# A transformer layer on eight cores: its first stage in quarters of the features, and the order of the first weight requests

### What does this kernel compute?

```python
c_act = jax.nn.silu(c)
mod = c_act @ w_ada[layer] + b_ada[layer]
shift1, scale1, gate1, shift2, scale2, gate2 = [m[:, None, :] for m in jnp.split(mod, N_MOD, axis=-1)]
h = _layernorm(x) * (1.0 + scale1) + shift1
mix = _token_mixer(h, w_in[layer], rel_bias[layer], attn_norm_g[layer],
                   lower_bounds[layer], gnorm_g[layer], w_o[layer])
x = _layernorm(ALPHA * x + gate1 * mix, ln1_g[layer], ln1_b[layer])
h = _layernorm(x) * (1.0 + scale2) + shift2
x = _layernorm(ALPHA * x + gate2 * _swiglu(h, w_ffn_in[layer], w_ffn_out[layer]),
               ln2_g[layer], ln2_b[layer])
```

### What was edited?

- For q = 0 to 3, TensorE multiplies blocks q and 4 + q of w_ada's eight, VectorE adds the bias for that quarter (`mod_quarter`), and TensorE transposes quarter q of all eight tiles. ScalarE evicts even tiles, VectorE odd tiles, through one PSUM bank each. The 1.0 of the scale goes into the bias once.
- Blocks are asked for in the order 0, 4, 1, 5, 2, 6, 3, 7; two more buffers (adaY, adaZ) hold some of them, so the first five are asked for without a wait. History weights of groups 0 and 1 follow; group 0 waits for block 0's use and group 1 for block 6's.
- The F half of the history weights gets a semaphore of its own; F units wait for it, I units for the other half.
- In group 0 the four F units come first and then the eight I units, with no transposes between them. `T1` comes after the first I unit.

```diff
     three, two = (0, 1, 2), (0, 1)
-    for gr in range(4):
+    put((0, 1, 2, 3, 4), [("F", 0, tg, hh) for tg in range(2) for hh in range(2)] + [("I", 0, 0)])
+    put(three, [("I", 0, T) for T in range(1, 8)])
+    for gr in range(1, 4):
         put(three, [("F", gr, 0, 0), ("F", gr, 0, 1)] + [("I", gr, T) for T in range(4)])
         put(three, [("F", gr, 1, 0), ("F", gr, 1, 1)] + [("I", gr, T) for T in range(4, 8)])
-        if gr > 0:
-            put(three, [("A", 7 + gr)])
+        put(three, [("A", 7 + gr)])
...
+    adaY = sb("adaY", W, [128, 16, 512], BF16)
+    adaZ = sb("adaZ", W + 16 * KB, [128, 16, 512], BF16)
...
-    ADA_SLOT = {i: (i + 1) % 3 for i in range(8)}
+
+    ADA_SLOT = {0: 0, 4: 1, 1: 2, 6: 1}
 
     def ada_slot(nb):
         return ADA_SLOT[nb] if nb < 8 else (1 if nb == 19 else 2)
 
     def ada_place(nb):
 
-        return (adaX, adaX_in) if nb >= 20 else (slot16[ada_slot(nb)], w16_in[ada_slot(nb)])
+        if nb >= 20:
+            return adaX, adaX_in
+        if nb in (5, 3):
+            return adaY, adaY_in
+        if nb in (2, 7):
+            return adaZ, adaZ_in
+        return slot16[ada_slot(nb)], w16_in[ada_slot(nb)]
...
-            if 3 <= nb < 8:
-                after("A", nb - 3)
+            if nb in (6, 3, 7):
+                after("A", {6: 4, 3: 5, 7: 2}[nb])
...
         def load_hist(gr):
             if gr < 2:
-                after("A", 5 + gr)
+                after("A", (0, 6)[gr])
             else:
                 after("I", gr - 2, 7)
             i = gr % 2
-            load(w16_in[i], slot16[i], 0, 256, w_in_v, C_F + gr * 256, "hist", gr, 0)
+            load(hf_in[i], slot16[i], 0, 256, w_in_v, C_F + gr * 256, gr)
             load(w16_in[i], slot16[i], 256, 256, w_in_v, C_I + gr * 256, "hist", gr)
...
-        for nb in range(8):
-            load_ada(nb)
+        load_ada(0)
+        load_ada(4)
+        load_ada(1)
+        load_ada(5)
+        load_ada(2)
+        load_ada(6)
+        load_ada(3)
+        load_ada(7)
         load_hist(0)
         load_hist(1)
         load_ada(8)
...
-        def need_h(*tiles):
+        def need_h(*tiles, q=3):
+
             for T in tiles:
                 if T < 8:
-                    once(a_h, "x", T, 2)
-                    once(v_h, "x", T, 3)
+                    once(v_h if T % 2 else a_h, "x", T, q)
...
-                once(w16_in[gr % 2], "hist", gr)
+                once(hf_in[gr % 2], gr)
...
                 gr, T = arg
+                once(w16_in[gr % 2], "hist", gr)
...
-        once(consts, "first")
-        once(a_const, "c_act")
-        for nb in range(8):
-            i = ada_slot(nb)
-            pe.wait_ge(w16_in[i].h, w16_in[i].at("A", nb))
+        def ada_start(nb):
+            place, sem = ada_place(nb)
+            pe.wait_ge(sem.h, sem.at("A", nb))
+            if nb % 4 > 0:
+                pe.wait_ge(v_mod.h, v_mod.at("sc", nb % 4 - 1))
             for j in range(4):
                 col = nb * 4 + j
                 for k in range(16):
-                    mm = pe.matmul(ps[7][:, col:col + 1], slot16[i][:, k, j * 128:(j + 1) * 128], c_act[:, k:k + 1], start=k == 0, stop=k == 15)
+                    mm = pe.matmul(ps[7][:, col:col + 1], place[:, k, j * 128:(j + 1) * 128], c_act[:, k:k + 1], start=k == 0, stop=k == 15)
             pe_unit.inc(mm, "A", nb)
 
-        def x_tr(T):
-            pe.wait_ge(a_norm.h, a_norm.at("x", T))
-            for q in range(4):
-                if T > 0 and q % 2 == 0:
-                    pe.wait_ge(a_h.h, a_h.at("x", T - 1, q))
-                elif T > 0:
-                    pe.wait_ge(v_h.h, v_h.at("x", T - 1, q))
-                for c4 in range(4):
-                    c = q * 4 + c4
-                    mm = pe.transpose(ps[3 + q][:, c4 * 128:(c4 + 1) * 128], xrow[T][:, c * 128:(c + 1) * 128], ident_f[:])
-                pe_tr.inc(mm, "x", T, q)
+        def x_tr(T, q):
+            once(a_norm, "x", T)
+            if T >= 2 or q > 0:
+                tq = (T - 2, q) if T >= 2 else (T + 6, q - 1)
+                sem = v_h if T % 2 else a_h
+                pe.wait_ge(sem.h, sem.at("x", *tq))
+            for c4 in range(4):
+                c = q * 4 + c4
+                mm = pe.transpose(ps[5 + T % 2][:, c4 * 128:(c4 + 1) * 128], xrow[T][:, c * 128:(c + 1) * 128], ident_f[:])
+            pe_tr.inc(mm, "x", T, q)
+
+        once(consts, "first")
+        once(a_const, "c_act")
+        for q in range(4):
+            ada_start(q)
+            ada_start(4 + q)
+            for T in range(8):
+                x_tr(T, q)
...
-                pe.wait_ge(a_h.h, a_h.at("x", 7, 0))
+                pe.wait_ge(a_ev.h, a_ev.at("F", 0, 1, 1))
...
-        once(v_mod, "sc1")
+        once(v_mod, "sc", 3)
         pe_tr.inc(pe.transpose(ps[7][0:32, 128:256], modfm[:, 0:32], ident_f[:]), "mod1")
-        for T in range(4):
-            x_tr(T)
-        for gr in range(4):
+        for tg in range(2):
+            unit("F", 0, tg, 0)
+            unit("F", 0, tg, 1)
+        for T in range(8):
+            unit("I", 0, T)
+        for gr in range(1, 4):
             unit("F", gr, 0, 0)
-            if gr == 0:
-                x_tr(4)
             unit("F", gr, 0, 1)
-            if gr == 0:
-                x_tr(5)
-            else:
-                k_tr(gr - 1, 0)
+            k_tr(gr - 1, 0)
             unit("I", gr, 0)
             unit("I", gr, 1)
-            if gr == 0:
-                x_tr(6)
-            else:
-                k_ds(gr - 1, 0)
+            k_ds(gr - 1, 0)
             unit("I", gr, 2)
             unit("I", gr, 3)
-            if gr == 0:
-                x_tr(7)
-            else:
-                k_tr(gr - 1, 1)
+            k_tr(gr - 1, 1)
             unit("F", gr, 1, 0)
             unit("F", gr, 1, 1)
-            if gr > 0:
-                k_ds(gr - 1, 1)
+            k_ds(gr - 1, 1)
             unit("I", gr, 4)
             unit("I", gr, 5)
-            if gr > 0:
-                ln_tr(6 + 2 * gr)
+            ln_tr(6 + 2 * gr)
             unit("I", gr, 6)
             unit("I", gr, 7)
-            if gr > 0:
-                ln_tr(7 + 2 * gr)
-                unit("A", 7 + gr)
+            ln_tr(7 + 2 * gr)
+            unit("A", 7 + gr)
...
-            if T == 0 and q == 0:
-                a.wait_ge(v_mod.h, v_mod.at("sc1"))
+            if T == 0:
+                a.wait_ge(v_mod.h, v_mod.at("sc", q))
             for c4 in range(4):
                 c = q * 4 + c4
-                ins = act(hT[T // 4][:, c, (T % 4) * 128:(T % 4 + 1) * 128], ps[3 + q][:, c4 * 128:(c4 + 1) * 128], AF.Identity,
+                ins = act(hT[T // 4][:, c, (T % 4) * 128:(T % 4 + 1) * 128], ps[5][:, c4 * 128:(c4 + 1) * 128], AF.Identity,
...
-        for T in range(4):
-            x_quarter(T, 0)
-            x_quarter(T, 2)
+        for q in range(4):
+            for T in range(0, 8, 2):
+                x_quarter(T, q)
+        tables_silu()
+        for tg in range(2):
+            h_tanh(0, tg, 0)
+            h_tanh(0, tg, 1)
+        h_i(0, 0)
         a.wait_ge(pe_tr.h, pe_tr.at("mod1"))
         a_mod.inc(act(modT[0:32, :], ps[7][0:32, 128:256], AF.Copy), "T1")
-        for gr in range(4):
+        for T in range(1, 4):
+            h_i(0, T)
+        tables_exp()
+        h_ln(0, 0)
+        h_ln(0, 1)
+        h_i(0, 4)
+        h_i(0, 5)
+        h_exp(0, 0)
+        h_i(0, 6)
+        h_i(0, 7)
+        x_rstd(8)
+        x_rstd(9)
+        h_exp(0, 1)
+        for gr in range(1, 4):
             tables_silu()
             h_tanh(gr, 0, 0)
-            if gr == 0:
-                x_quarter(4, 0)
-                x_quarter(4, 2)
             h_tanh(gr, 0, 1)
-            if gr == 0:
-                x_quarter(5, 0)
-                x_quarter(5, 2)
-            h_i(gr, 0)
-            h_i(gr, 1)
-            if gr == 0:
-                x_quarter(6, 0)
-                x_quarter(6, 2)
-            h_i(gr, 2)
-            h_i(gr, 3)
-            if gr == 0:
-                x_quarter(7, 0)
-                x_quarter(7, 2)
+            for T in range(4):
+                h_i(gr, T)
...
+        def mod_quarter(q):
+
+            v.wait_ge(pe_unit.h, pe_unit.at("A", 4 + q))
+            for which in range(2):
+                cols = slice(which * 16 + 4 * q, which * 16 + 4 * q + 4)
+                ins = v.tensor_tensor(out=modfm[:, cols], in0=ps[7][:, cols], in1=bada[:, cols], op=ALU.add)
+            v_mod.inc(ins, "sc", q)
...
+        v_const.inc(v.tensor_scalar(out=bada[:, 16:32], in0=bada[:, 16:32], scalar1=1.0, scalar2=None, op0=ALU.add), "bada")
...
-        v.wait_ge(pe_unit.h, pe_unit.at("A", 7))
-        v_mod.inc(v.tensor_tensor(out=modfm[:, 0:32], in0=ps[7][:, 0:32], in1=bada[:, 0:32], op=ALU.add), "m1")
-        v.wait_ge(v_mod.h, v_mod.at("m1"))
-        v_mod.inc(v.tensor_scalar(out=modfm[:, 16:32], in0=modfm[:, 16:32], scalar1=1.0, scalar2=None, op0=ALU.add), "sc1")
```

(36 more changed lines are left out.)

### Where does the old version spend its time?

How to read it: one execution, slowest core, us unless ns; L and a number is a source line. 1 busy time by engine, 2 the same in 40 slices (tenths; PEclk the granted TensorE clock), 3 DMA queues, 4 the chain that set the end, 5 groups by cost and what they waited for, 6 DMA issues and landing times.

```text
span 2081.1 us, 33157 instructions; the slowest of 8 cores (2046.6 to 2081.1 us)
## 1 busy us (share of the span) xinstructions
PE 1854.1 (89%) x12355; PEld 987.1 (47%) x12355; DVE 845.8 (41%) x1425; ACT 608.5 (29%) x1263; POOL 351.4 (17%) x482
## 2 busy tenths in 40 slices
PE   0117999999999999999898899999999999999997
PEld 0115666556565545555443444444444444444443
DVE  4004564367777873555679610010010110033058
ACT  3005543345556664666335500000000001000000
POOL 1130211211111013110103032212222211010100
PEclk9999999988789999999899999999999999999999
DMA  9999798858676339552969699998867775975765
GB/s 234 152 153 182 113 129 152 111 80 128 90 110 96 56 42 114 62 66 34 195 216 153 117 107 147 116 117 96 85 64 74 81 80 77 185 155 102 132 181 210
DMA packets 270541, 249.42 MB, mean 120 GB/s; under 512 B 10448, under 2 KB 252592, under 8 KB 265008
## 3 DMA queue, kind: packets, MB, share of 16 engines
q0 software_dynamic: 249216, 167.80, 66.8%
q1 hardware_dynamic: 21168, 79.50, 11.6%
HBM read 391.91 MB, written 23.12 MB: 199 GB/s over the span
## 4 chain that ended last, share of the span: by engine, by line
PE 72%; DMA 11%; DVE 7%; ACT 4%; issue 4%; POOL 1%; another core or an unknown queue 1%; DVEq 0%; ACTq 0%; POOLq 0%
PE pp_S L1174 13%; PE pp_ps L1174 13%; PE pp_ps L730 9%; DMA sb_slot<-w_ada 7%; PE pp_ps L734 6%; PE pp_H L1188 5%; PE pp_S L1188 5%; PE pp_ps L1188 4%; PE pp_ps L1097 3%; PE pp_S L730 2%; DVE sb_sS L1836 2%; PE pp_S L1097 2%; PE pp_S L734 2%; DMA sb_slot<-w_f 2%; DMA sb_adaX<-w_ada 2%
## 5 line engine op out<-in xcount | busy, mean ns | idle before, releaser
L1174 PE MATMUL pp_S<-sb_h2T,sb_slot 128*128 128x512 bf16 x1408 | 313.3, 381 | 11.1 <-ACT sb_h2T L1232 7.4
L1174 PE MATMUL pp_ps<-sb_h2T,sb_slot 128*128 128x512 bf16 x1408 | 311.1, 379 | 0.0
L1174 PEld LDWEIGHTS pp_S<-sb_h2T,sb_slot 128*128 128x128 bf16 x1408 | 137.8, 98 | 177.8 <-issue 14.9
L1174 PEld LDWEIGHTS pp_ps<-sb_h2T,sb_slot 128*128 128x128 bf16 x1408 | 137.6, 98 | 165.7
L425 POOL DMA_DIRECT2D sb_slot<-w_f x176 | 130.6, 781 | 429.7 <-PE pp_ps L1174 400.4
L730 PE MATMUL pp_ps<-sb_hT,sb_half 128*128 128x512 bf16 x592 | 157.6, 418 | 0.0
L747 PE MATMUL pp_H<-sb_c_act,sb_slot 128*128 128x1 bf16 x512 | 14.8, 165 | 152.6 <-DMA sb_slot<-w_ada 152.6
L1232 ACT ACTIVATE sb_P<-sb_sS,sb_nmx 128x640 bf16<-128x640 f32 x128 | 105.0, 820 | 109.7 <-DVE sb_nmx L1841 109.6
L2051 DVE TENSOR_TENSOR sb_actT<-sb_sgb,pp_S 128x512 bf16<-128x512 f32 x44 | 30.2, 687 | 260.6 <-PE pp_S L1174 260.6
L2051 DVE TENSOR_TENSOR sb_actT<-sb_sgb,pp_ps 128x512 bf16<-128x512 f32 x44 | 30.2, 687 | 259.9 <-PE pp_ps L1174 259.9
L730 PE MATMUL pp_ps<-sb_hT,sb_slot 128*128 128x512 bf16 x528 | 122.9, 389 | 11.1 <-ACT sb_th L1232 7.2
(11 more groups left out here) (212 smaller groups left out, 2547.8 us busy)
## 6 DMA issues: line engine op xcount, KB each, us to landing
sb_slot<-w_f POOLq DMA_DIRECT2D x176, 256.0 KB, 15.9
sb_slot<-w_ada POOLq DMA_DIRECT2D x80, 512.0 KB, 18.0
sb_ringE<-w_f POOLq DMA_DIRECT2D x44, 512.0 KB, 8.8
sb_xb<-xs SPq DMA_DIRECT2D x16, 1024.0 KB, 17.2
sb_slot<-w_in POOLq DMA_DIRECT2D x64, 256.0 KB, 14.5
sb_half<-w_in POOLq DMA_DIRECT2D x64, 256.0 KB, 12.1
sb_slot<-w_o POOLq DMA_DIRECT2D x20, 512.0 KB, 14.0
sb_x1p<-xs SPq DMA_DIRECT2D x8, 1024.0 KB, 12.9
```

Source lines behind the costliest of these rows:

```text
L1174: mm = pe.matmul(ps[b_ + part], slot16[i][:, kc, part * 256 + c0:part * 256 + c0 + 128], h2T[:, kc, th_ * 512:(th_ + 1) * 512], start=kc = ...
```

### How fast was the old version?

| | |
|---|---|
| time, median of 3 runs | 2075.09 us (2069.04 to 2075.25) |
| profiled execution | 2082.6 us, its slowest core's span 2081.1 us (core 0) |
| spans of the cores | 2046.6 to 2081.1 us |
| busy, core 0 | PE 1854.1 us (89%), DVE 845.8 (41%), ACT 608.5 (29%), POOL 351.4 (17%) |
| the chain that ended last | PE 72%, DMA 11% (of it sb_slot<-w_ada 7%), DVE 7%, ACT 4% |

### What was predicted before the run?

Transfers bound the kernel until the last modulation block (165.5 us), then VectorE's scans; 20 us saved there mostly swallowed (2 gained to 2 lost), the block some 5 us sooner: sum 5 us off, 2070 us, range 2056 to 2084.

### What happened to the run time?

Change in run time: +0.36%.

The changed kernel is slower: 2080.49 us median of 19 runs against 2072.76 us for 19 runs of the kernel before in the same rounds, a ratio of 1.0036 with a 95% interval of 1.0025 to 1.0046. Single executions far above both medians are left out of the ratio. The profiled execution took 2076.18 us (slowest core 2074.6 us), less than the profiled one of before (2081.1 us); one execution of either kernel spreads by more than this difference, so the traces are read for where the first stage stands and not for their spans.

The account below looks back on a forecast made before the run.

Parts of the forecast that it names:

- the last block would come some 5 us sooner, if anything: Last modulation block, used at 165.5 us before: steadier requests may bring its landing forward by some 5 us.
- some 2.5 MB of history weights: Transfers ahead of the last modulation block: rates were read as holding about 2.5 MB of history weights before it.
- The wait for tiles 8 and 9: Behind the last block: late modulation row delays both tiles to 49 to 51 us, scans to 50 to 54, before 52.3.
- between 2 us gained and 2 lost: First stage behind the last block: what remains of the 20 us saving after VectorE's wait for tiles 8 and 9.
- One term was too large: First stage behind the last block: it leaves TensorE some 20 us earlier, were nothing else waiting.
- What TensorE does behind the stretch: Behind VectorE's first history-gate scans, 217.85 us into the span: TensorE's work from the first key transposes stays the same.

### Why was the prediction wrong?

The prediction was 5 us faster (2070 us, range 2056 to 2084). The time was 0.36% slower (7.5 us at 2073 us); it lies in the range, on the other side of no change.

**The main cause.** Two delays in series, each larger than what the hidden transposes won. The last modulation block was used 10 us later, because five blocks were asked for at once instead of three. And behind it TensorE stood idle for 13.05 us (core 0), because the modulation row is copied out behind the F units: tiles 8 and 9 are asked for after it, and VectorE takes their statistics ahead of the scans, for which ScalarE waits before it frees the PSUM bank of TensorE's next unit. The first state product of the history, behind which both are over, gives their sizes (median core): 228.4 us in the kernel before, 239.8 with the change, 229.8 with the row alone put back ahead of the F units, 230.3 with no more than three blocks asked for at a time, and 222.5 with both. So the transposes hidden under the transfers won 5.9 us, and against that the late block alone cost 7.3 and the late row alone 7.8.

In the time of the slowest core only the row shows. Put back alone it took the ratio from 1.0036 to 0.9998 (0.9968 to 1.0028); between two pairs of kernels measured in the same rounds, which differ in the row alone, it took off as much (1.0040 to 0.9997, 1.0029 to 0.9988). With at most three blocks asked for at a time and the row late the ratio stayed at 1.0029 (1.0001 to 1.0058). The span of the median core did come back then: 2060.0 us against 2060.5 in the kernel before, where a kernel with both delays stood 7.2 us above it (2074.9 against 2067.7).

**The step that failed: the last block would come some 5 us sooner, if anything.** This was the only term that the forecast was made of, and it came out with the other sign: 8.8 us later on the profiled core (174.3 against 165.5 us), 10 us on the median core. The prediction read a saturated queue and some 2.5 MB of history weights moved ahead of the block, and took those as what could be won. They were not won: 29.3 MB were moved up to the block before and 29.1 MB after. It never asked what asking for five blocks at once instead of three does to the rate. The rate fell to 89 GB/s from 104 to 117 us, at 0.56 of the busy share instead of above 1, with three blocks still to be used (core 0; 89 to 120 GB/s over the eight cores). Asking for the last three blocks 24 to 34 us sooner only moved the dip, to 130 to 143 us; with no more than three blocks asked for at a time no stretch was left in which all cores dip (core 0 had 155 GB/s from 104 to 130 us), and the block was used at 162.6 us on the median core, as in the kernel before (162.9). So depth, not lateness, made the dip. That it comes from transfer engines which run apart, so that some have nothing left while the slowest still holds a block back, was not shown: the traces here give the engines' mean only. The Trainium skill, "DMA: Bandwidth & Descriptors", section "Why a DMA increments its semaphore by 16 and not by 1", says that a transfer runs on up to 16 engines which finish independently and that all of them have to be done before its data has landed. A halved busy share with blocks outstanding agrees with that.

**The wait for tiles 8 and 9 was seen and sized nearly right.** The prediction put the row's store at 28 us behind the last block, the landing of the tiles at 49 to 51, and the scans at 50 to 54. Measured: 30.1 us, 48.2 and 51.9 us (statistics of tile 8 and of tile 9), 54.6 us. With no more than three blocks asked for at a time and nothing else undone the first state product came 1.9 us later than before on the median core (230.3 against 228.4): the saving was swallowed whole, at the edge of the forecast, which was between 2 us gained and 2 lost. In the kernel as it was timed the key transpose stood 62.2 us behind the last block (median of the eight cores) against 59.8 us before.

**One term was too large, without effect on the sum.** The stage was to leave TensorE some 20 us earlier behind the last block. Group 1's first F unit started 41.8 us behind the block instead of 52.9, so it was 11 us: 3.3 us from the earlier start of the F units and 7.8 us from the four transposes that no longer stand between the units. Since the wait took all of it, the sum was not touched.

**What TensorE does behind the stretch was taken as unchanged.** Of the 13.2 us by which the median core's first key transpose was late, 11.4 were left at the first state product and 7.5 in the time. Part of the first step is a wait of the kernel before, 1.62 us for VectorE's copy of the keys, that is no longer there. Of the 11.4 us, 11.1 are left at the first unit of the attention's keys (339.6 against 328.5 us on the median core) and 9.5 at the first attention scores (402.4 against 392.9 us). What takes up the last 2 us behind that was not looked for.

### What carries over to other kernels?

Work hidden under a wait is won only up to the next thing that hung on its end: here a small copy moved behind 16 us of matmuls, two tiles were asked for behind it, and one in-order engine met those tiles ahead of the work that mattered. Look for such a chain before counting the hidden work, and move the copy or the work. More transfers asked for at once are not free even with the buffers to spare: with three blocks in flight the last one came 10 us sooner than with five. Where the metric is the slowest of eight cores, a saving on the median core may not show in the time; read the spans of all cores before calling it lost.

### What did the runs show of the hardware?

With five blocks of 2048 x 512 asked for at once the transfer rate fell for 13 us with blocks still outstanding, in the same stretch on all eight cores (89 to 120 GB/s, on core 0 at 0.56 of the busy share; 79 to 83 GB/s where the later blocks were asked for sooner). With at most three there was no such common dip; a single core's lowest stretch of 13 us had 119 to 138 GB/s. Nor could GpSimd always run ahead: where blocks 6, 3 and 7 were asked for at 56, 79 and 97 us on top of the first five, the last quarter of block 7 waited 19.67 us to be issued, for nothing the profile names.

The idle stretch on TensorE cost more than its length. Stretches of the changed kernel, core 0 (granted clock third from the end), and two finer ones:

```profile
216.00:219.50 3.50, 3.44 (x16) 1.37 (x14) 0.00 (x0) 0.00 (x0) 2.92 (x4) 1.00 1.05 286
219.50:232.50 13.00, 0.00 (x0) 0.00 (x0) 8.95 (x14) 1.91 (x4) 3.02 (x5) 0.65 1.04 277
232.50:239.00 6.50, 6.46 (x28) 2.90 (x29) 5.63 (x5) 4.75 (x11) 0.00 (x0) 0.66 1.32 171
...
226.00:230.00 4.00, 0.00 (x0) 0.00 (x0) 3.71 (x6) 0.00 (x0) 0.00 (x0) 0.50 1.10 333
238.00:240.00 2.00, 2.00 (x23) 1.75 (x22) 1.89 (x2) 0.60 (x1) 0.00 (x0) 1.00 1.26 152
```

The granted clock fell from 2.4 GHz (1.00) to 1.2 GHz (0.50) during the 13 us in which TensorE had nothing to do, and was back at 2.4 GHz only from 238 us, when most of the work behind the gap was done. The F unit behind the gap took 5.79 us; an F unit at the full clock took 3.4 to 3.6 us. So the wait cost its 13.05 us and 2 us more.
